# Early table calls on ScalarE, and two short convolutions moved into the first rounds of the grouped heads

### Which function is being tuned?

```python
def odd_mixer(h_l, h_c, w_in, w_out, ...):
    q_l, k_l, v_l, hy_l = jnp.split(h_l @ w_in, offs, axis=-1)
    ...                                        # q and k: rms_norm, rope; k, v of the context appended
    yc_l = sweep_query_blocks(lambda qb: gqa_attend(qb, k_all, v_all), q_l)   # softmax attention, 8 heads of 64
    yd_l = hyena(hy_l, conv_w, conv_b, ...)
    y_l = jnp.concatenate([merge_heads(yc_l), yd_l], axis=-1) @ w_out

def hyena(u, conv_w, conv_b, ..., skip):
    u = dwconv3(u, conv_w, conv_b)             # the short convolution: 3 taps over the tokens
    x0, x1, val = jnp.split(u, 3, axis=-1)
    z = (val * x1).astype(F32)
    ...                                        # y: a long convolution of z, through a Fourier transform
    return (x0.astype(F32) * (y + skip.astype(F32) * z)).astype(u.dtype)
```

### What does the change do?

`act_table(func)` is a one-column activation on a constant, then a wait for it; it is called with Sqrt after the sigmoids of each MLP tile, after each attention list and before the norms at the end of `ffn0`, and with Exp before each attention list. The two convolutions `conv(0)` and `conv(1)` leave their place ahead of VectorE's grouped-head list and stand in its steps 0 and 1, each after that step's maxima and the scaling of the step before. `hu.0` and `hu.1` get the fixed banks 2 and 6; the round-robin counter does not move for them.

```diff
-        def pe_feature_block(wname, label, ..., after=None):
+        def pe_feature_block(wname, label, ..., after=None, at_bank=None):
...
-                    ps = open_bank(f"{label}.{(m0 + m) // per}")
+                    ps = open_bank(f"{label}.{(m0 + m) // per}", at_bank and at_bank[m // per])
...
+        def act_table(func):
+
+            activation(SM[:, 253:254], K("one"), func).then_inc(scalar_done, act.one())
+            act.wait_ge(scalar_done, act.n)
...
                     act.mark("read " + n, f"sg{i}.{h}.{t}")
+                act_table(ACT.Sqrt)
                 if t == 0:
                     act_rms("mod e" if i else "mix1", 0, four((JK5 if i else JK3)[:, 0, :]))
...
+            act_table(ACT.Exp)
             act_pairs("band", band_steps, PB3, {1: last_values})
+            act_table(ACT.Sqrt)
...
             for s in range(S):
                 if s:
+                    act_table(ACT.Sqrt)
                     for t in range(2):
                         act_rms("mod o", t, HT[:, 0:4, SEQ:512])
...
-            pe_feature_block("hin0", "hu", m0=0, after={0: turn_heads})
+            pe_feature_block("hin0", "hu", m0=0, after={0: turn_heads}, at_bank=(2, 6))
...
             hu_out(1)
+            act_table(ACT.Exp)
             act_pairs("gqa", gqa_steps, PB7)
+            act_table(ACT.Sqrt)
...
             dve.mark("gqa heads")
-            conv(0, 1)
-
...
-            dve_pairs("gqa", gqa_steps, PB7, between={1: lambda: long(0), 2: lambda: long(1)})
+            dve_pairs("gqa", gqa_steps, PB7, between={0: lambda: conv(0), 1: lambda: (conv(1), long(0)), 2: lambda: long(1)})
```

More of the change, by code:

```diff
@@ L356, in weight_used, with pe_feature_block @@
             pe.mark("slot of " + name)
-        def pe_feature_block(wname, label, tok=SEQ, kt=KT, tiles=4, act_of=None, m0=0, col=None, after=None):
+        def pe_feature_block(wname, label, tok=SEQ, kt=KT, tiles=4, act_of=None, m0=0, col=None, after=None, at_bank=None):
             w = weight(wname)
```

### What did one profiled run look like?

How to read it: one execution, slowest core, us unless ns; L and a number is a source line. 1 busy time by engine, 2 the same in 40 slices (tenths; PEclk the granted TensorE clock), 3 DMA queues, 4 the chain that set the end, 5 groups by cost and what they waited for, 6 DMA issues and landing times.

```text
span 2009.6 us, 26366 instructions
## 1 busy us (share of the span) xinstructions
PE 1967.1 (98%) x11574; PEld 1388.9 (69%) x11574; DVE 1128.8 (56%) x1583; ACT 385.7 (19%) x801; POOL 14.2 (1%) x28
## 2 busy tenths in 40 slices
PE   8998999999999999999999999999999999999998
PEld 7775658954594698447854558888874466659973
DVE  4554757654365466444426835455555665736776
ACT  3313101000314101012113722111110212321110
POOL 0000000000000000000000000000000000000000
PEclk9999999999999999999999999999999999999999
DMA  6647764453443244532241011222224453124442
GB/s 250 258 159 309 286 284 184 168 204 152 167 168 126 105 172 167 215 133 90 84 188 63 1 43 42 91 99 99 89 84 156 186 204 147 43 84 168 168 155 96
DMA packets 23329, 295.85 MB, mean 147 GB/s; under 512 B 2784, under 2 KB 3200, under 8 KB 5168
## 3 DMA queue, kind: packets, MB, share of 16 engines
q1 hardware_dynamic: 21024, 280.70, 36.8%
q0 software_dynamic: 2192, 13.47, 1.8%
HBM read 293.08 MB, written 1.08 MB: 146 GB/s over the span
## 4 chain that ended last, share of the span: by engine, by line
PE 90%; DVE 7%; DMA 1%; ACT 1%; issue 1%; SPq 0%; DVEq 0%; ACTq 0%
PE bank L352 88%; DMA ring<-in_W 1%; PE bank L715 1%; DVE small L884 1%; DVE arena L905 1%; PE bank L808 0%; DVE arena L726 0%; DVE arena L898 0%; DVE arena L669 0%; DVE arena L879 0%; ACT arena L842 0%; DVE arena L625 0%; DVE arena L2693 0%; DVE HT L2565 0%; DVE ADR L1088 0%
## 5 line engine op out<-in xcount | busy, mean ns | idle before, releaser
L352 PE MATMUL bank<-arena 64*64 64x64 f32 (+8 forms) x4548 | 628.9, 318 | 13.3 <-issue 3.5
L352 PEld LDWEIGHTS bank<-arena 128*128 128x128 f32 (+3 forms) x4548 | 433.0, 167 | 194.6 <-issue 155.0
L352 PE MATMUL bank<-HT,ring 128*128 128x128 f32 (+1 forms) x2448 | 408.0, 325 | 4.5 <-DMA ring<-in_W 2.1
L352 PEld LDWEIGHTS bank<-HT,ring 128*128 128x128 f32 x2448 | 362.6, 192 | 44.5 <-issue 9.2
L352 PE MATMUL bank<-ring,arena 128*128 128x512 f32 (+1 forms) x674 | 295.5, 593 | 0.0
L352 PEld LDWEIGHTS bank<-ring,arena 128*128 128x128 f32 (+1 forms) x674 | 126.9, 190 | 155.5 <-issue 155.1
L352 PE MATMUL bank<-ring,HT 128*128 128x512 f32 (+1 forms) x480 | 189.4, 552 | 1.0 <-ACT HT L2063 0.8
L352 PE MATMUL bank<-arena,ring 128*128 128x128 f32 (+4 forms) x1158 | 187.2, 322 | 0.0
L352 PEld LDWEIGHTS bank<-arena,ring 128*128 128x128 f32 (+3 forms) x1158 | 165.4, 189 | 15.1 <-issue 2.0
L352 PEld LDWEIGHTS bank<-ring,HT 128*128 128x128 f32 x480 | 85.4, 190 | 97.8 <-issue 94.6
L724 ACT ACTIVATE arena<-bank 128x512 f32<-128x512 f32 (+2 forms) x97 | 51.8, 566 | 420.6 <-PE bank L352 418.9
(11 more groups left out here) (315 smaller groups left out, 1498.0 us busy)
## 6 DMA issues: line engine op xcount, KB each, us to landing
ring<-in_W SPq DMA_DIRECT2D x118, 2048.0 KB, 7.8
arena<-in_W SPq DMA_DIRECT2D x7, 2048.0 KB, 12.7
ring<-in_W SPq DMA_DIRECT2D x6, 1536.0 KB, 8.7
ring<-in_W SPq DMA_DIRECT2D x4, 1024.0 KB, 9.0
arena<-in_rel POOLq DMA_DIRECT2D x1, 2048.0 KB, 11.1
arena<-in_rpb POOLq DMA_DIRECT2D x1, 2048.0 KB, 9.7
arena<-gate_rows POOLq DMA_DIRECT2D x1, 2048.0 KB, 15.3
X<-in_x SPq DMA_DIRECT2D x2, 512.0 KB, 5.8
```

Of the source, the lines that this page charges most:

```text
L352: return nc.tensor.matmul(out_, lhsT, rhs, start=start, stop=stop, skip_group_check=True)
```

### How fast was the old version?

| | |
|---|---|
| time, median of 3 runs (lowest to highest) | 2010.23 us (2009.66 to 2011.19) |
| the profiled execution: own time, span in the trace | 2011.44 us, 2009.6 us |
| TensorE matmul busy | 1967.1 us, 98% of the span |
| VectorE busy | 1128.8 us, 56% |
| ScalarE busy | 385.7 us, 19% |
| mean granted TensorE clock | 0.995 |
| chain that ended last, by engine | PE 90%, DVE 7%, DMA 1%, ACT 1%, issue 1% |
| ScalarE table loads at `act_rms` (L2550), sigmoid (L2202), exponentials (L842) | 7, 4 and 2, of 1283 ns each |
| TensorE waiting for the scaling in `dve_unit` (L2557), whole span | 2.7 us in 2 waits |

### Did it help?

New time over old: 1.0023, so close to no change.

| | before | after |
|---|---|---|
| time, median (lowest to highest), 12 runs each | 2010.18 us (2007.79 to 2012.9) | 2015.25 us (2013.37 to 2018.32) |
| ratio of the runs | | 1.0023, 95% interval 1.0015 to 1.0032 |
| profiled execution: own time, span | 2011.44 us, 2009.6 us | 2015.55 us, 2013.7 us |
| mean granted TensorE clock | 0.995 | 0.993 |
| TensorE, VectorE, ScalarE busy | 1967.1, 1128.8, 385.7 us | 1968.1, 1129.4, 387.9 us |

The change costs 5.07 us by the medians, 3 to 6.4 us by the interval. TensorE's busy time rose by 1.0 us and the others' hardly moved, so the time must be in waits of TensorE and in matmuls that ran slower.

A forecast was written before the change was run, and what follows sets the result against it. TensorE was taken to bound the kernel wherever the change acts, so only its waits count. Waits of 1.3 and 4.1 us sum to 5.4 us lost, against at most 0.5 us won; forecast 2015.9 us, range 2012.8 to 2019.5 us.

The forecast's parts named there:

- a sum of 5.4 us for the move: Grouped-head list: convolutions moved behind results of the list make TensorE lose 5.4 us, and nothing later gives it back.
- at most 0.5 us won by the table calls: All early activation table loads, each 1.28 us, together: they win about nothing, 0.5 us at most.
- 1.3 + 4.1: Grouped-head list: step 1's scores start 1.3 us later, awaiting bank 2; TensorE stands another 4.1 us before long(0), awaiting bank 6.
- the square-root loads: Table loads ahead of transposes that TensorE reaches microseconds after the norm is ready; part of the at most 0.5 us.
- those ahead of the exponentials: Band list: load hidden under 7.13 us of matmuls; grouped heads: TensorE did not wait for the exponentials; about nothing won.
- a clash over bank 6: Bank 6 may collide with a rotation bank still unread, costing another 2 us; left open as not tellable from the rows.

### Why was the prediction right, and what it had wrong?

The measured loss was 5.07 us. The forecast was 5.7 us, from a sum of 5.4 us for the move and at most 0.5 us won by the table calls; for the 0.3 us above its sum it names no term.

**The main cause, as predicted: VectorE's convolutions became a condition of TensorE's next work.** Before, VectorE did the first while TensorE was on the last weight block and the scores of step 0 of the grouped heads, and TensorE waited 1.87 us for the second. After, the first stands behind the row maxima of step 0, and the scores of step 1 need its bank: a wait of 3.07 us. The second stands behind the maxima of step 1 and the scaling of step 0, and the first long convolution needs its bank: a wait of 4.06 us. Together that is 5.26 us more waiting (7.13 us against 1.87 us), where the prediction had 1.3 + 4.1 = 5.4 us. With the move alone, without a single table call, the kernel took 2016.42 us against 2009.35 us of the kernel before, timed beside it, a ratio of 1.0043 with an interval of 1.0029 to 1.0056. With both convolutions placed in step 0 the second wait was 0.56 us, and the kernel took 2011.44 us, ratio 1.001. The fixed banks were not timed without the move; in the kernel before, the first convolution was done at 1731.17, ahead of the end of step 0's scores at 1731.60, so by estimate they cost nothing.

**Missed: the clock.** The prediction took matmuls at one speed. Behind the first wait the granted clock fell from 1.00 to 0.50, and the 36 matmul records of the two long convolutions and the scores between them took 9.90 us. With fill matmuls put into the two waits the clock stayed at 1.00 and they took 8.43 us, with the real work starting just as late; the time was 2012.69 us against 2009.35 us. So the clock cost another 1.47 us by the traces. The Trainium skill, page "TensorE: Matmul & The Clock Gate", section "HAM oscillation — how this bites in real kernels", describes matmuls that run at half rate after TensorE has stood idle; the granted clock of 0.5 and the run with fills agree with it.

**Wrong: that the table loads win about nothing.** The prediction said that "the square-root loads sit ahead of transposes that TensorE reaches microseconds after the norm is ready". That holds for the transposes, but ScalarE works through its list in order: behind the norm of the second tile at the end of the first MLP stands the copy of a product bank that TensorE was already waiting for. Calling the table up early cut that wait from 2.05 to 0.78 us, by 1.27 us, in every kernel that had the calls. The prediction allowed at most 0.5 us for all of them. With the calls alone nothing later took it back in the trace. Its worth in the whole time could not be resolved: with the calls alone the kernel took 2009.53 us against 2009.35 us, ratio 0.9999, interval 0.9991 to 1.0008. The other loads, those ahead of the exponentials among them, won TensorE nothing, as predicted: from TensorE's transposes of the second tile, right behind this wait, to the end of the span it took 1456.1 us both before and with the calls alone. The Trainium skill, page "ScalarE: Activation LUTs", section "What ACT_TABLE_LOAD costs", gives 1283 ns for a load plus about 1380 ns of draining for each switch of sets. The trace agrees with the first figure; of the second it shows nothing here, as the root started 1.29 us after the load did (549.41 to 550.70 us), so the measurement decides for 1.3 us.

**The close total was partly luck.** 5.26 us of waits plus 1.47 us of clock less 1.27 us of table load is 5.46 us, against 5.07 us measured (3 to 6.4 us by the interval). The waits were foreseen for the right reason and nearly to size. The clock and the table load, of which the first was left out and the second held to be near nothing, cancel but for 0.20 us, and the prediction foresaw neither.

**Not borne out: a clash over bank 6.** The prediction left open another 2 us in case bank 6 still held an unread product of the heads' rotation when the second half of the Hyena block's x0 was due. TensorE went from the first half (1711.56) over the rotation matmuls (1718.57) to the second (1720.73) without a wait after the change, as before.

### What carries over to other kernels?

Work of a second engine that frees a bank belongs where its inputs come ready, not where that engine has a gap in its list: put behind a result of the list, it waits for the very engine that waits for it. When a change lengthens the waits of TensorE, as here from one of 1.87 us to two of 3.07 and 4.06 us, look at the granted clock of the matmuls behind them and add what they lose to the waits. And ask of an activation table load not only who waits for that activation, but what stands behind it in ScalarE's list.

### What did the runs show of the hardware that was not expected?

What the clock costs behind nearly the same waits differed between two traces. In the changed kernel, with waits of 3.07 and 4.06 us, the scores between them still ran at 1.00, and 1.47 us was lost behind them. In the kernel with the move but no table calls, with waits of 3.06 and 4.05 us, the clock had fallen by the time those scores began: they took 2.06 us in place of 1.13 us, the 36 records behind the second wait 10.48 us in place of 8.43 us, and 2.98 us was lost in all. The traces do not show why.

The second wait was not needed for the fall. With both short convolutions placed in step 0, and so waits of 3.06 and 0.56 us with 1.13 us of matmuls between them, the loss was 10.12 - 8.43 = 1.69 us. With the single wait of 1.87 us before the change, the clock stayed at 1.00.
